# The end of the first attention: when the first heads are normed, how the output parts are cut, and what comes first, residual or weight split

**Trace summary.** The page is one execution under the profiler, slowest core; times in us unless marked ns, Lnnn a source line. Parts: engine busy times, 40 slices in busy tenths (PEclk is TensorE's granted clock), DMA queues, the critical chain, the costliest instruction groups (busy, mean ns, idle before and its releaser), DMA issues.

```text
span 1636.1 us, 25272 instructions
## 1 busy us (share of the span) xinstructions
PE 1514.5 (93%) x9938; PEld 1164.3 (71%) x9938; DVE 817.0 (50%) x1435; ACT 594.7 (36%) x1032; POOL 181.2 (11%) x171
## 2 busy tenths in 40 slices
PE   7998899998989999889989899999898989999997
PEld 6775899997679999888989754544657864444544
DVE  6867666676766666685566421111545441111213
ACT  4565544434654444534444211111424421111111
POOL 1000522253004332300000000000200000000000
PEclk9998999998999999989999899999999989999998
DMA  9041655444134545434511699999624169999993
GB/s 395 4 155 52 222 183 194 155 155 155 53 136 155 203 165 199 155 127 183 205 53 59 256 418 429 428 429 428 273 103 155 52 260 425 429 428 428 428 429 122
DMA packets 28753, 379.66 MB, mean 232 GB/s; under 512 B 3446, under 2 KB 4854, under 8 KB 5760
## 3 DMA queue, kind: packets, MB, share of 16 engines
q1 hardware_dynamic: 27312, 373.92, 57.3%
q0 software_dynamic: 928, 4.30, 0.7%
q10 hardware_dynamic: 432, 0.32, 0.1%
HBM read 377.45 MB, written 1.09 MB: 231 GB/s over the span
## 4 chain that ended last, share of the span: by engine, by line
PE 67%; DMA 16%; DVE 9%; ACT 3%; POOL 2%; issue 2%; SPq 0%; DVEq 0%; ACTq 0%; POOLq 0%
DMA ring<-w_expert_dram 15%; PE psum L1535 13%; PE psum L1071 13%; PE psum L1073 12%; PE psum L1072 12%; PE psum L1528 2%; PE psum L1093 2%; DVE weight_low L2101 2%; PE psum L1517 1%; POOL xn L1019 1%; PE psum L1428 1%; PE psum L1426 1%; PE psum L1427 1%; PE psum L1358 1%; PE psum L1348 1%
## 5 line engine op out<-in xcount | busy, mean ns | idle before, releaser
L1071 PE MATMUL psum<-x_high,weight_low 128*128 128x256 f32 (+1 forms) x1248 | 371.0, 297 | 32.9 <-DVE weight_low L2101 12.7
L1072 PE MATMUL psum<-x_low,weight_high 128*128 128x256 f32 (+1 forms) x1248 | 361.5, 290 | 0.0
L1073 PE MATMUL psum<-x_high,weight_high 128*128 128x256 f32 (+1 forms) x1248 | 361.5, 290 | 0.0
L2101 DVE TENSOR_TENSOR weight_low<-ring,weight_high 128x1024 fp32r<-128x1024 f32 x196 | 257.5, 1323 | 124.9 <-ACT weight_high L1682 124.4
L1535 PE MATMUL psum<-ring,xn 128*64 128x512 f32 x1152 | 263.2, 612 | 20.2 <-DMA ring<-w_expert_dram 19.8
L1071 PEld LDWEIGHTS psum<-x_high,weight_low 128*128 128x128 f32 x1248 | 242.8, 195 | 49.2 <-issue 21.7
L1682 ACT ACTIVATE weight_high<-ring 128x1024 fp32r<-128x1024 f32 x196 | 205.2, 1053 | 152.2 <-PE psum L1073 126.3
L1072 PEld LDWEIGHTS psum<-x_low,weight_high 128*128 128x128 f32 x1248 | 242.5, 194 | 1.7 <-issue 1.2
L1073 PEld LDWEIGHTS psum<-x_high,weight_high 128*128 128x128 f32 x1248 | 243.2, 195 | 0.0
L1535 PEld LDWEIGHTS psum<-ring,xn 128*64 128x64 f32 x1152 | 91.6, 141 | 188.1 <-issue 188.1
L1071 PE MATMUL psum<-hidden_high,weight_low 128*128 128x272 f32 (+1 forms) x512 | 147.2, 287 | 2.8 <-DVE hidden_low L2323 2.8
(11 more groups left out here) (339 smaller groups left out, 2114.3 us busy)
## 6 DMA issues: line engine op xcount, KB each, us to landing
ring<-w_expert_dram SPq DMA_DIRECT2D x108, 2048.0 KB, 16.0
ring<-w_dense_dram SPq DMA_DIRECT2D x68, 2048.0 KB, 8.2
arena<-scratch_dram POOLq DMA_DIRECT2D x1, 3328.0 KB, 12.8
constants_sb<-constants_dram SPq DMA_DIRECT2D x1, 1287.5 KB, 7.8
hT<-x_dram SPq DMA_DIRECT2D x1, 1088.0 KB, 5.2
constants_sb<-constants_dram SPq DMA_DIRECT2D x1, 1056.0 KB, 15.9
out_dram<-xn SPq DMA_DIRECT2D x8, 128.0 KB, 1.8
arena<-scratch_dram POOLq DMA_DIRECT2D x1, 832.0 KB, 14.2
```

Source lines behind the costliest of these rows:

```text
L1071: pe.matmul(o, wl[:, c % 4, cols], high, start=start, stop=False)
L1072: pe.matmul(o, wh[:, c % 4, cols], low, start=False, stop=False)
L1073: return pe.matmul(o, wh[:, c % 4, cols], high, start=False, stop=stop)
L2101: v.tensor_tensor(split_view(wl, (name, j), c), quarter_view((name, j), q), split_view(wh, (name, j), c).bitcast(F32), ALU.subtract).then_ ...
```

**Starting point.**

| What | us |
|---|---|
| median of three runs | 1632.76 (1629.13 to 1633.09) |
| the profiled execution's own time | 1637.88 |
| its span in the trace | 1636.1 |
| TensorE busy, matmuls (share of the span) | 1514.5 (93%) |
| VectorE busy | 817.0 (50%) |
| ScalarE busy | 594.7 (36%) |

**Reference program.**

```python
def _even_mixer(h, ...):
    qa, ka, va, qb, kb, vb = jnp.split(h @ w_in, EVEN_SPLITS, axis=-1)
    ...
    oa = _diff_attention(qa, ka, va, lam, table, pos)       # p0 - lam * p1, 4 heads of 128
    oa = _rmsnorm(oa, subln) * (1.0 - lam_init)
    ...
    ob = _gqa_dense(qb, kb, vb)                             # 8 heads of 64
    mix = jnp.concatenate([oa.reshape(B, L, -1), ob.reshape(B, L, -1)], axis=-1)
    return mix @ w_out

h = h + _even_mixer(_rmsnorm(h, norm_attn[0]), ...)
h = h + _sq_relu_mlp(_rmsnorm(h, norm_mlp[0]), w_up[0], w_down[0])
```

**Modification.** The parts "oa" 6 and 7 move from steps 22 and 23 to 24 and 25. The norms of heads 0 and 1 move from step 22 to 25, that of head 2 from step 25 to 26. The high and low parts of heads 0 and 1 move from step 24 to 27, those of head 2 from 27 to 28. The squares get four places in place of two, and the sums and "ob" parts other banks of PSUM. The first five "ob" parts take chunks 0 and 1 for all five, then chunk 2, then chunk 3, where before they took chunks 0 to 2 of one part after the other, two of them ahead of the sum of head 3. In the "ob" parts VectorE adds the residual before it splits the next quarter of weights (the first part excepted).

```diff
-    HALF0 = {16 + n: n for n in range(8)}
-    SUBLN0 = {22: (0, 1), 25: (2,), 28: (3,)}
+    HALF0 = {n + (16 if n < 6 else 18): n for n in range(8)}
+    SUBLN0 = {25: (0, 1), 26: (2,), 28: (3,)}
+    SUBLN_BANK0 = {0: 0, 1: 1, 2: 2, 3: 5}
+    HIGH0 = {27: (0, 1), 28: (2,)}
     SPLIT0 = 15
-    EARLY0 = {n: b for n, b in enumerate((0, 1, 2, 3, 5))}
+    EARLY0 = {n: b for n, b in enumerate((3, 4, 0, 1, 2))}
...
             for h in SUBLN0.get(s, ()):
-                put(("subln", h), *((5,) if h == 0 else ()))
+                put(("subln", h), SUBLN_BANK0[h])
...
-    vT, head_rms, sub_sq, sub_rms = spare[:, 0:2, :], spare[:, 2:7, :], spare[:, 2:4, :], spare[:, 4:8, :]
+    vT, head_rms, sub_sq, sub_rms = spare[:, 0:2, :], spare[:, 2:7, :], spare[:, 0:4, :], spare[:, 4:8, :]
...
@@ TensorE
-            pe.matmul(o[:, 0:T0], const("ones"), sub_sq[:, h % 2, :], start=True, stop=True).then_inc(psum_full, 1)
+            pe.matmul(o[:, 0:T0], const("ones"), sub_sq[:, (h + 2) % 4, :], start=True, stop=True).then_inc(psum_full, 1)
...
-            if s == 28:
-                half_product(("ob", 0), range(3), True, False)
-                half_product(("ob", 1), range(3), True, False)
...
-        for n in (2, 3, 4):
-            half_product(("ob", n), range(3), True, False)
+        for n in range(5):
+            half_product(("ob", n), range(2), True, False)
+        for n in range(5):
+            half_product(("ob", n), (2,), False, False)
         for n in range(5):
             half_product(("ob", n), (3,), False, True)
         for n in range(5, 8):
@@ ScalarE
-            act.activation(sub_sq[:, h % 2, :], xn[:, h, :], ACT.Square).then_inc(subsq_ready, 1)
+            act.activation(sub_sq[:, (h + 2) % 4, :], xn[:, h, :], ACT.Square).then_inc(subsq_ready, 1)
...
-            if s in (24, 27):
-                for h in ((0, 1) if s == 24 else (2,)):
-                    act.wait_ge(sub_done, h + 1)
-                    act.activation(xh[:, h, :], xn[:, h, :], ACT.Copy).then_inc(xh_ready, 1)
+            for h in HIGH0.get(s, ()):
+                act.wait_ge(sub_done, h + 1)
+                act.activation(xh[:, h, :], xn[:, h, :], ACT.Copy).then_inc(xh_ready, 1)
@@ VectorE
+            for k in HIGH0.get(s, ()):
+                low_output(k)
             for h in SUBLN0.get(s, ()):
                 subnorm(h)
-            if s in (24, 27):
-                for k in ((0, 1) if s == 24 else (2,)):
-                    low_output(k)
...
         for n in range(8):
-            stay_ahead(("ob", n))
+            if n == 0:
+                stay_ahead(("ob", 0))
             v.wait_ge(dve_drained, uses["oa", n]["drained"])
             residual(("ob", n), n, 1, T0, 0)
+            stay_ahead(("ob", n))
```

**Estimate beforehand.** No filled engine was taken as the bound, but a chain through VectorE, ScalarE and TensorE at the first attention's tail. The last maximum 8.5 us sooner, partly given back, left about 4.3 us: 1628.3 us, range 1625.0 to 1632.5.

**Outcome.** Run time stayed within half a per cent, down by 0.29%.

The median of 20 runs is 1627.66 us, against 1632.77 us for 20 runs of the kernel before, 5.1 us less by the medians. The ratio of the two groups of runs is 0.9971 with a 95% interval of 0.996 to 0.9982, a gain of 4.7 us (2.9 to 6.5). Single runs reach from 1622.01 to 1633.3 us, so that one execution alone says little here. The two profiled executions differ by more, 1636.1 and 1625.7 us of span; only 5.9 us of that lie ahead of the MLP's start, where the change is.

What follows compares the result with a forecast made beforehand.

Steps and rivals of the forecast that it cites:

- the MLP starting 4.3 us sooner: Behind the first attention: output parts end near 168.7 us against 172.9, so the MLP starts about 4.3 us sooner.
- the last maximum would start near 136.7 us: VectorE, last unit of the first attention: its maximum is taken near 136.7 us, 8.5 us sooner than 145.19.
- TensorE waited for this maximum: TensorE, tail of the attention: waits 4.38 us ahead of one value product, 1.79 us ahead of the last.
- the last value product could start near 146 us: TensorE, end of the attention loop: the last value product starts near 146 us in place of 152.76.
- its gain of 8.5 us would be partly given back: Tail of the attention: norms in a row, idle TensorE from about 149 to 154 us and low-clock matmuls leave about 4.3 us.
- the start of the row of norms: VectorE: four norms in a row from about 145.3 us, when roots come; 10.6 us plus about 2 us of other work.
- a last reciprocal at 154.8: VectorE, last of the four norms: its reciprocal starts near 154.8 us, against 161.45 before.
- the first 45 matmuls: TensorE, output parts: 45 matmuls of chunks 0 to 2 end near 161.7 us; chunk 3 started at 165.26 before.
- About 20 matmuls at the low clock: TensorE, start of the output parts: some 20 of 45 matmuls take 0.23 us each, the rest 0.126.
- The adverse case: Roots come later, TensorE keeps the low clock: 96 matmuls at 0.23 us from 155 end near 177; kernel takes 1637 us.

**Why the prediction was right in its outcome, and which terms were off.**

The main cause of the gain is the place of the first two norms. Before, VectorE took them ahead of the last unit's maximum, which so started 13.26 us after the first maximum of unit 21 (the third unit from last, called the mark below); after the change it starts 4.68 us after it, and the MLP that follows the attention starts 5.96 us sooner. The runs part these 5.96 us, each by the trace of one execution:

- With all of the change but the move of output parts 6 and 7, the last maximum started 7.1 us sooner and the MLP 5.18 us sooner than before. With the move of these two parts alone, the last maximum started 1.5 us sooner and the MLP 0.82 us.
- With only the order of the chunks and of residual and weight split, the MLP started 0.40 us sooner, and the time stayed the same (12 runs, ratio 1.0003, interval 0.999 to 1.0016). With the steps of the norms and parts changed and these two orders left as before, the time fell by as much as with the whole change (12 runs, ratio 0.9971, as for the whole change).
- So about 4.8 us come from the later norms, up to 0.8 us from the two parts and their weight split, and some 0.4 us from the rest, of which the shorter wait for the residual (0.83 to 0.48 us) is 0.35. The two small shares are no larger than what the number of matmuls at half the clock changes from one trace to the next (23 in place of 18 is 0.5 us), and the large one is a difference, as no run moved the norms alone.

The forecast was 1628.3 us, with the MLP starting 4.3 us sooner; 1627.66 us was measured. The most likely outcome in the forecast was a change within 0.3%, at 0.54, with over 0.3% faster at 0.41; the measured 0.29% lies at the border between them, and its interval (0.18 to 0.40%) covers both. Point by point:

- That the last maximum would start near 136.7 us: it started at 136.68.
- That TensorE waited for this maximum, 4.38 us ahead of one value product and 1.79 ahead of the last: the first of these was misread. The trace puts the end of the 4.38 us down to a residual addition on VectorE, which freed a bank and stood behind the same two norms. With parts 6 and 7 moved alone this wait was gone, and the MLP started only 0.82 us sooner.
- That the last value product could start near 146 us: it started at 144.19.
- That its gain of 8.5 us would be partly given back by four norms in a row on VectorE, a wait of TensorE and slow matmuls behind it: this held. The last value product came 8.6 us and the last norm 8.8 us sooner after the mark, and 5.96 us were left at the MLP. From the wait on, TensorE is the limit: it has 96 matmuls to do, with one more wait of 0.48 us among them. When the low parts of heads 0 and 1 were made ahead of the norm of head 2, the first of these matmuls started 1.65 us sooner and the MLP 1.93 us sooner, even though the last norm came 0.6 us later. When the wait was filled with products of constants, the clock stayed up and the MLP started 1.82 us sooner.
- The mis-sized term is the start of the row of norms: it was put at 145.3 us, with about 2 us of other work between the norms, and a last reciprocal at 154.8 (these terms add up to about 155.3). It began at 143.43, with 0.35 us for a residual and 1.06 us for three low parts between, and the last reciprocal started at 152.75, 2 us sooner than forecast. TensorE's wait so ended at 152.27 and not near 154, the first 45 matmuls near 159.8 and not 161.7, and the parts near 167 and not 168.7. That is why 5.96 us were gained here and not 4.3. ScalarE was ready sooner than the sum had it: its part of the weight split that moved began at 139.39 us, the roots at 142.91.
- About 20 matmuls at the low clock were forecast; there were 18 in the execution profiled. The adverse case, all five parts at the low clock and 1637 us, didn't occur in any trace (its 96 matmuls are those of all eight parts; five parts have 60). A fall of the clock further ahead, which the forecast had no term for, did occur: with only the steps of the norms and parts changed it cost 3.15 us in the execution profiled. How often it does in the kernel after the change isn't known.
- The end result lies closer to the forecast than the terms do, and that is in part luck: the gain over the whole kernel, 4.7 us with an interval from 2.9 to 6.5, can't tell 4.3 from 5.96 us.
- What isn't shown is how much of the 5.96 us is the clock. The waits of 4.38 and 1.79 us ahead of the last two value products are gone, and the time at the lower clock is halved: by the mean granted clock from 145 to 160 us, 13.8 us before and 6.9 after. No run parts this from the earlier start.

The Trainium skill, page "TensorE: Matmul & The Clock Gate", section "HAM oscillation — how this bites in real kernels", tells of a matmul kernel that waits for data between groups of matmuls and starts each group with the clock throttled to half; the trace of the changed kernel agrees, with 4.54 us of wait and then a spacing of 0.227 us, against 0.126 us when that wait was filled.

**What to carry to other kernels.**

A maximum that starts a chain of exponentials, transposes and products should not stand behind work on the same engine that nobody waits for yet; look in the timeline for what an engine does between the moment its input was ready and the moment it took it. The longest wait in the list isn't by itself the one to remove: freed of its 4.38 us wait for a bank, a value product ran 6 us sooner and the end moved by 0.8 us, as the last maximum still started only 1.5 us sooner. When a few microseconds are at stake in a long kernel, compare a landmark behind the changed stretch, counted from a mark ahead of it, and take the time only from many runs. Read the granted clock beside each landmark, as it alone can move one by some microseconds.

**What the runs showed of the hardware.**

- The clock of TensorE fell in one execution and not in others at the same point of the same instructions: behind a wait of 1.27 us, a value product took 3.22 us (granted clock 0.54 from 138 to 142 us) in the trace of the kernel with only the steps of the norms and parts changed, and 1.73 to 1.74 us with the clock at 1.00 in three other traces. In that stretch alone it cost 3.15 us. The Trainium skill, page "TensorE: Matmul & The Clock Gate", section "What's actually happening", says that the window of the monitor behind the clock runs freely and isn't reset when a kernel starts, so that the number of slow matmuls varies from run to run; the traces here fit that (18 slow matmuls behind a wait of 4.54 us with the whole change, 25 behind 4.53 us with only the steps changed), but no run tests it.
- The part behind the MLP's start, the same work in all eight traces, took from 1453.0 to 1461.8 us, and the time of a whole run goes with the mean clock granted to TensorE in it: of the 20 runs after the change, the three with 0.968 or more took 1622.0 to 1625.7 us, and the five with 0.964 or less 1629.1 to 1632.5 us. What makes the clock fall more often in one run than in another was not traced.
- A reciprocal of 128x272 in fp32 took VectorE 1.84 to 1.85 us in these traces, against 0.44 us for an elementwise product of the same size, and after the change four of them make up 7.4 of the 11.2 us from the start of the first to the end of the last.
